# A streaming-encoder block with 32 experts: the turned products with v, and the weighted sum of SH2's weights moved to GpSimd

### What does this kernel compute?

```python
mod = silu(c) @ w_ada + b_ada                    # (1024) @ (1024 x 6144)
sh1, sc1, gt1, sh2, sc2, gt2 = split(mod, 6)
h = rmsnorm(x, g_pre_mix) * (1 + sc1) + sh1
z = h @ w_in                                     # cq, ckv, kr, qc, kc, vc
p = softmax(q @ k.T * scale + mask_or_bias)      # per head and block of 128 queries
o = concat(p_a @ v_a, p_b @ v_b) @ w_o
x = x + gt1 * rmsnorm(o, g_post_mix)
h = rmsnorm(x, g_pre_ffn) * (1 + sc2) + sh2
f = moe(h)          # top 4 of 32, clamped SwiGLU, w_gu 1024 x 2048 and w_down 1024 x 1024 each
x = x + gt2 * rmsnorm(f, g_post_ffn)
```

### Which lines change?

1. SH2's sum is made by GpSimd (eight multiplications and seven additions of 128x1024), started when it has prepared the biases `b3`. Its `ada_end` stands in the attention's first group on TensorE; the row is added by VectorE in the second. SC2 and GT2 move two groups later.
2. p is divided by its row sum ahead of the transposes: VectorE inverts the sums, GpSimd multiplies. The product with v is turned (v stationary, p moving), so it leaves PSUM as `oT`; `o_sb` and its 16 transposes are gone. Six buffers for p, four groups ahead.
3. The last unit of weights comes in two halves with a semaphore each; two of the filler matmuls' places near the end are gone.
4. At the end the multiplication with GT2 is made before the norm is known, in halves, and GpSimd's addition is gone.

```diff
+            w = ada_w(ada_at[SH2])
+            pool.wait_ge(S["silu"], 1)
+            for j in range(KC):
+                if j in ada_starts(SH2):
+                    pool.wait_ge(L["sh2"][j // 4], 16)
+                link(nc.gpsimd.tensor_scalar(w[:, j, :], w[:, j, :], rcc[:, j:j + 1], None, ALU.mult))
+                if j:
+                    link(nc.gpsimd.tensor_tensor(w[:, 0, :], w[:, 0, :], w[:, j, :], ALU.add))
+            nc.gpsimd.memset(small[:, 130:131], 0.0).then_inc(S["sums_far"], 1)
...
+            for i, (mixer, b, heads) in enumerate(GROUPS):
...
+                pool.wait_ge(S["inv_ok"], i + 1)
+                nc.gpsimd.tensor_tensor(p3, p3, sums_of(i).unsqueeze(2).to_broadcast([P, n, K]),
+                                        ALU.mult).then_inc(S["p_ok"], 1)
...
-            pe.wait_ge(S["q_sb"], 1)
-            pe.wait_ge(S["sums_ok"], 2)
-            ada_end(SH2, 3, 0)
...
+                if i == 0:
+                    pe.wait_ge(S["sums_far"], 1)
+                    ada_end(SH2, 7, QW)
...
-                  mm(ps[:, 4 + part % 2, h * VD:(h + 1) * VD], pT[:, i % 2, j * P:(j + 1) * P],
-                     vals[:, kb, h * VD:(h + 1) * VD], start=(kb == 0), stop=(kb == b))
+                  mm(ps[64 * (h % 2):64 * (h % 2) + 64, 4 + part % 2, (h // 2) * P:(h // 2 + 1) * P],
+                     vals[:, kb, h * VD:(h + 1) * VD], pT[:, i % 2, j * P:(j + 1) * P],
+                     start=(kb == 0), stop=(kb == b))
...
-                    if ends:
-                        keep_clock(1 + d, TR)
+                    if ends and d == 0:
+                        keep_clock(1, TR)
...
+                        if ends and (d, k) == (1, 2):
+                            pe.wait_ge(L["dn_end"], 16)
...
-            keep_clock(1, TR)
             total = pe.value_load(tab[0:1, T_J + E:T_J + E + 1], min_val=E, max_val=JOBS)
...
-            ada_sums(SH2)
             mod_row(2, GT1, 7, QW)
...
+            def inverse(i):
+                dve.wait_ge(S["exp_ok"], i + 1)
+                v.reciprocal(sums_of(i), sums_of(i)).then_inc(S["inv_ok"], 1)
...
+                v.tensor_tensor(out_sb[:, t, 512:D], ps[:, 2 * t + 1, :], bc[GT2][:, 512:D], ALU.mult).then_inc(
+                    S["u_far"], 1)
...
+                v.scalar_tensor_tensor(out_sb[:, t, :], out_sb[:, t, :], rstd[:, t:t + 1], xs[:, t, :],
+                                       ALU.mult, ALU.add).then_inc(S["res_ok"], 1)
```

More of the change, by code:

```diff
@@ L57 @@
 SC_BANK = [0, 1, 6]
+PB = 6
 GROUPS = []
@@ L111, in build @@
         b3 = sb("b3", [3 * E, 2 * F], BF16)
-        small = sb("small", [P, 136])
+        small = sb("small", [P, 136 + 4 * PB])
         ident = cst[:, C_ID:C_ID + P]
@@ L158, in build @@
         xn = take([P, TH, D], start=base_q)
-        s_sb = take([P, 3, 512], start=base_w)
-        p_sb = take([P, 3, 512], start=base_w + 1536)
-        pT = take([P, 2, 512], start=base_w + 3072)
+        p_sb = take([P, PB, 512], start=base_w)
+        pT = take([P, 2, 512], start=base_w + 512 * PB)
         assert base_w + 4096 <= base_q
-        o_sb = take([P, TH, D], start=base_q)
         b_gu_f = take([3 * E, 2 * F], start=base_qT)
@@ L224, in build, with sums_of @@
         ssq, rms, rstd = small[:, 44:52], small[:, 52:60], small[:, 60:68]
-        nmax = small[:, 68:80]
+        nmax = small[:, 136:136 + 4 * PB]
         rsum = small[:, 80:112]
-        rrec = small[:, 112:120]
         nb_neg = small[:, 120:122]
         gsum = small[:, 122:124]
+        def sums_of(i):
+            mixer, b, heads = GROUPS[i]
+            first = (2 * mixer + b) * HEADS + heads[0]
+            return rsum[:, first:first + heads[-1] - heads[0] + 1:heads[1] - heads[0]]
         ones = small[:, 128:129]
@@ L237, in build @@
             "x", "c", "cst", "bada", "gain", "gcol", "wq", "wkv", "relb", "bgu", "adaA", "adaB", "winA", "winQ", "winK",
-            "winV", "gt1", "wo", "sh2", "sc2", "gt2", "rows", f"bc{GT1}", f"bc{SH2}", f"bc{SC2}", f"bc{GT2}", "wr", "bd")}
+            "winV", "gt1", "wo", "sh2", "sc2", "gt2", "rows", f"bc{GT1}", f"bc{SH2}", f"bc{SC2}", f"bc{GT2}", "wr", "bd", "dn_end")}
         for n in ("adaA", "adaB", "gt1", "sh2", "sc2", "gt2"):
@@ L242, in build @@
         S = {n: sem(n) for n in (
-            "ones_ok", "sums_ok", "c_exp", "silu", "x_sq", "x_rms", "xn_ok", "xT_ps", "ada_ps", "mod_ok", "col_ps", "col_ok",
+            "ones_ok", "sums_ok", "sums_far", "c_exp", "silu", "x_sq", "x_rms", "xn_ok", "xT_ps", "ada_ps", "mod_ok", "col_ps", "col_ok",
             "hT_act", "hT_dve", "za_ps", "qc_ps", "kc_ps", "vc_ps", "qc_sb", "kc_sb", "vc_sb", "za_sb", "lat_sq", "lat_rms",
             "lat_n", "lat_ps", "lat_T", "q_ps", "kv_ps", "q_sb", "k_sb", "v_sb", "q_rot", "qk_ps", "qT_act", "qT_dve",
-            "b3_ok", "sc_ps", "sc_sb", "max_ok", "exp_ok", "pT_ps", "pT_act", "pT_dve", "pv_ps", "o_ok", "oT_ps", "oT_act",
-            "oT_dve", "wo_ps", "o_rms", "x1_ok", "x1_sq", "x1_rms", "h2_ok", "h2T_ps", "h2T_sb", "hb_ok", "hb_sub", "rows_clear",
+            "b3_ok", "sc_ps", "sc_sb", "max_ok", "exp_ok", "inv_ok", "p_ok", "pT_ps", "pT_act", "pT_dve", "pv_ps", "oT_sb",
+            "wo_ps", "o_rms", "x1_ok", "x1_sq", "x1_rms", "h2_ok", "h2T_ps", "h2T_sb", "hb_ok", "hb_sub", "rows_clear",
             "lg_ps", "g_exp", "gate_ok", "M_ok", "G_ok", "cnt_ps", "nb_ok", "end_ps", "je_ok", "row_ps", "tab_ok", "pos_ok", "GT_ps",
@@ L250, in build @@
             "sel_ok", "selG_ok", "gath_ps", "xg_ok", "gate_ps", "glu_ok", "comb_ps", "selT_ps", "selT_sb", "gm_ok", "sig_ok", "act_ok",
-            "actT_ps", "actT_sb", "y_sb", "f_rms", "res_mul", "res_sum", "res_ok", "stored")}
+            "actT_ps", "actT_sb", "y_sb", "f_rms", "sq_near", "sq_far", "u_far", "ssq_ok", "rstd_ok", "res_ok", "stored")}
         arrived = [sem(f"unit_arrived{u}") for u in range(RING)]
@@ L300, in load, with load_halves @@
             sp.dma_start(weights(m, u), src.rearrange("a p k n -> p (a k) n")).then_inc(arrived[place(m, u)], 16)
+        def load_halves(sp, e, m):
+            src = dn_v[e:e + 1, :, KC // 2:, :].rearrange("a p k n -> p (a k) n")
+            sp.dma_start(weights(m, UNITS - 1)[:, 0:2, :], src[:, 0:2, :]).then_inc(arrived[place(m, UNITS - 1)], 16)
+            sp.dma_start(weights(m, UNITS - 1)[:, 2:4, :], src[:, 2:4, :]).then_inc(L["dn_end"], 16)
         block = ctx.enter_context(nc.Block())
@@ L375, in follow @@
                     sp.wait_ge(used[u], jobs_done)
-                    load(sp, e + ahead, (m + ahead) % TURN, nu)
+                    if isinstance(e, int) and (e + ahead, nu) == (E - 1, UNITS - 1):
+                        load_halves(sp, E - 1, (m + ahead) % TURN)
+                    else:
+                        load(sp, e + ahead, (m + ahead) % TURN, nu)
             with sp.Fori(0, E // TURN) as turn:
@@ L382, in _ @@
             for t in range(TH):
-                sp.wait_ge(S["res_sum" if t == 0 else "res_ok"], 1)
+                sp.wait_ge(S["res_ok"], t + 1)
                 sp.dma_start(out_v[:, t, :], out_sb[:, t, :]).then_inc(S["stored"], 16)
@@ L415, in _, with row_out, row_spread @@
             nc.gpsimd.memset(small[:, 129:130], 0.0).then_inc(S["b3_ok"], 1)
-            for i, v in enumerate(SPREAD):
-                pool.wait_ge(S["mod_ok"], 3 + i)
[L420 to L424, removed]
+            w = ada_w(ada_at[SH2])
[7 more added lines that the diff above has]
+            nc.gpsimd.memset(small[:, 130:131], 0.0).then_inc(S["sums_far"], 1)
+            def row_out(i):
+                pool.wait_ge(S["mod_ok"], 3 + i)
+                pool.dma_start(rows_dram[i].rearrange("(g n) -> g n", g=4),
+                               mod[0:P:32, SPREAD[i], :]).then_inc(L["rows"], 16)
+            def row_spread(i):
+                pool.dma_start(bc[SPREAD[i]], rows_dram[i].partition_broadcast(P)).then_inc(L[f"bc{SPREAD[i]}"], 16)
+            row_out(0)
+            for i, (mixer, b, heads) in enumerate(GROUPS):
+                K, n = (b + 1) * P, len(heads)
+                p3 = p_sb[:, i % PB, :].rearrange("p (n k) -> p n k", n=n)
+                pool.wait_ge(S["inv_ok"], i + 1)
+                nc.gpsimd.tensor_tensor(p3, p3, sums_of(i).unsqueeze(2).to_broadcast([P, n, K]),
+                                        ALU.mult).then_inc(S["p_ok"], 1)
+                if i == 3:
+                    row_out(1)
+            row_out(2)
+            pool.wait_ge(L["rows"], 48)
+            pool.wait_ge(S["oT_sb"], 4)
+            for i in range(3):
+                row_spread(i)
+            row_out(3)
             pool.dma_start(wr, w_router[0].rearrange("(k p) n -> p k n", p=P)).then_inc(L["wr"], 16)
@@ L428, in _ @@
             pool.dma_start(bd, b_down[0]).then_inc(L["bd"], 16)
+            pool.wait_ge(L["rows"], 64)
+            row_spread(3)
             for t in range(TH):
@@ L439, in _ @@
                                             ALU.subtract).then_inc(S["hb_sub"], 1)
```

(112 more changed lines are left out.)

### What does the profiler show before the change?

How to read it: one execution, slowest core, us unless ns; L and a number is a source line. 1 busy time by engine, 2 the same in 40 slices (tenths; PEclk the granted TensorE clock), 3 DMA queues, 4 the chain that set the end, 5 groups by cost and what they waited for, 6 DMA issues and landing times.

```text
span 1182.2 us, 17674 instructions
## 1 busy us (share of the span) xinstructions
PE 967.1 (82%) x7002; PEld 397.7 (34%) x7003; DVE 259.0 (22%) x551; ACT 188.8 (16%) x338; POOL 42.7 (4%) x33
## 2 busy tenths in 40 slices
PE   4897998999998666666799987667778699889976
PEld 2574755433333121112233332112222233323322
DVE  1167534312111111111112111111111112112113
ACT  1102524111211111111112111111111111211112
POOL 1070012000000000000000000000000000000000
PEclk9998998799999898887999997888989999989998
DMA  9989557799999999999999999999999993999994
GB/s 349 349 301 363 209 221 291 288 416 367 419 418 418 418 418 418 418 418 418 418 419 418 418 418 417 417 418 417 419 418 417 417 417 124 419 418 419 418 416 198
DMA packets 83955, 448.51 MB, mean 379 GB/s; under 512 B 4340, under 2 KB 6460, under 8 KB 51068
## 3 DMA queue, kind: packets, MB, share of 16 engines
q1 hardware_dynamic: 82684, 445.77, 93.2%
q0 software_dynamic: 832, 2.39, 0.6%
q10 hardware_dynamic: 416, 0.00, 0.0%
HBM read 447.09 MB, written 1.06 MB: 379 GB/s over the span
## 4 chain that ended last, share of the span: by engine, by line
SPq 45%; PE 35%; DMA 11%; DVE 4%; issue 3%; ACT 1%; POOL 0%; DVEq 0%; ACTq 0%; POOLq 0%
SPq L300 43%; DMA mem<-in_w_gu_dram 9%; PE ps L795 8%; PE ps L817 4%; PE ps L773 4%; PE ps L507 2%; PE ps L608 2%; PE ps L813 2%; DMA mem<-in_w_in_dram 2%; PE ps L452 1%; PE ps L520 1%; PE ps L741 1%; PE ps L499 1%; PE ps L636 1%; PE ps L659 1%
## 5 line engine op out<-in xcount | busy, mean ns | idle before, releaser
L773 PE MATMUL ps<-mem 128*32 128x512 f32 x1472 | 212.4, 718 | 104.8 <-DMA mem<-in_w_gu_dram 104.8
L795 PE MATMUL ps<-mem 128*64 128x512 f32 x896 | 201.0, 602 | 23.6 <-DMA mem<-in_w_gu_dram 23.6
L773 PEld LDWEIGHTS ps<-mem 128*32 128x32 f32 x1472 | 45.5, 121 | 247.8 <-DMA mem<-in_w_gu_dram 159.0
L795 PEld LDWEIGHTS ps<-mem 128*64 128x64 f32 x896 | 64.7, 138 | 152.7 <-issue 112.5
L1299 DVE TENSOR_SCALAR mem<-ps 64x512 f32<-64x512 f32 x23 | 15.7, 683 | 453.2 <-PE ps L773 453.2
L1011 ACT ACTIVATE mem<-mem 128x512 f32<-128x512 f32 x37 | 23.3, 630 | 511.7 <-DVE mem L1299 315.0
L817 PE MATMUL ps<-mem 128*64 128x512 f32 x448 | 99.2, 595 | 4.3 <-DVE mem L1313 4.3
L813 PE MATMUL ps<-mem 128*32 128x512 f32 x736 | 86.4, 601 | 14.3 <-DVE mem L1313 9.3
L741 PE MATMUL ps<-mem 64*128 64x512 f32 x296 | 78.0, 647 | 0.0
L1304 DVE TENSOR_SCALAR mem<-ps 128x512 f32<-128x512 f32 x14 | 9.7, 692 | 282.0 <-PE ps L795 282.0
L685 PE MATMUL ps<-mem 128*128 128x64 bf16 x1824 | 67.9, 196 | 0.0
(11 more groups left out here) (208 smaller groups left out, 673.6 us busy)
## 6 DMA issues: line engine op xcount, KB each, us to landing
mem<-in_w_gu_dram SPq DMA_DIRECT2D x128, 2048.0 KB, 25.6
mem<-in_w_down_dram SPq DMA_DIRECT2D x64, 2048.0 KB, 30.6
mem<-in_w_ada_dram SPq DMA_DIRECT2D x11, 2048.0 KB, 16.7
mem<-in_w_in_dram SPq DMA_DIRECT2D x3, 2048.0 KB, 19.1
mem<-in_w_o_dram SPq DMA_DIRECT2D x1, 4096.0 KB, 22.5
mem<-in_w_ada_dram SPq DMA_DIRECT2D x2, 1024.0 KB, 18.7
mem<-rows POOLq DMA_DIRECT2D x4, 512.0 KB, 5.7
mem<-in_w_in_dram SPq DMA_DIRECT2D x1, 1664.0 KB, 20.0
```

Source lines behind the costliest of these rows:

```text
L773: last = mm(ps[FEW * g:FEW * g + FEW, GATE, :], xgT[:, kk * SLOT:kk * SLOT + FEW], weights(m, u)[:, k, 512 * g:512 * g + 512], start=False ...
L795: last = mm(ps[SLOT * g:SLOT * g + SLOT, GATE + bank, :], xgT[:, kk * SLOT:(kk + 1) * SLOT], weights(m, u)[:, k, bank * F + 512 * g:bank * ...
```

### How fast was the old version?

| what | value |
|---|---|
| median of 3 runs | 1182.06 us |
| the profiled execution, own time / span | 1184.16 us / 1182.2 us |
| mean granted TensorE clock | 0.931 of full |
| busy: PE, DVE, ACT, POOL | 967.1, 259.0, 188.8, 42.7 us |
| DMA | 448.51 MB, mean 379 GB/s |

### What did the forecast say?

From the experts on, the weights' stream was taken to bound the kernel. Front 9 us lost, attention 1.5 lost and 2 regained, tail 2.9 gained: near 5 us longer, so 1187 us, range 1175 to 1195 us.

### What happened to the run time?

Slower: a run takes 1.4% more time than it did.

The changed kernel took 1197.46 us in the median of 4 runs (1196.53 to 1200.59), the kernel before 1181.61 us beside it (1179.1 to 1183.44): a ratio of 1.0137, 95% interval 1.0113 to 1.0161. The profiled execution took 1196.53 us, its span is 1194.7 us.

A forecast was written before the change was run, and what follows sets the result against it.

The forecast's parts named there:

- bound by the weights' stream: Experts onward: the weights' stream sets the duration, so time won or lost before it shifts the end by as much.
- Slower: Whole kernel: near 5 us longer; chance 0.45 of slower by over 0.5%, 0.38 within 0.5%.
- 9 us lost before the k/v product: Front: GT1's row comes behind the small rotations, so the k/v product starts at 108 to 113 us, not 102.6.
- the strongest way to the other side: Front: GpSimd and VectorE hardly hinder each other on small operations; 7.5 us gained, 1171 us; faster by over 0.5%: 0.17.
- each of VectorE's small rotations waits for one whole GpSimd instruction: Front: kr's 12 small rotations, each with two SBUF inputs, alternate with GpSimd's instructions, up to 112 us.
- an estimated 1 us: GpSimd's sum of SH2: assumed time of one multiplication, beside 2.1 us for an addition.
- 112 us: Front: about when GpSimd's sum of SH2, started at 83 us, was expected to end.
- p's longer way: Attention: the inversion and GpSimd's multiplication lengthen the filling by about 1.5 us; in steady state they hide.
- the fillers and the shorter end: Tail: fillers of 1.99 us go, another filler gives 0.3 us, the shorter end 0.6 us: 2.9 us gained.
- the outputs' transposes: Attention: dropping these transposes and their waits gives back 2 us.

### Why was the prediction wrong?

**The main cause.** The kernel became slower mainly because the change moved TensorE's code by 33 instructions. In the new place TensorE fetches the loop over the experts anew in every turn: 93 instruction packets, not 19, and 5 to 10 us of standing at each of nine jumps back. With nine empty 1x1 products at the start of TensorE's program, which put the loop back to within two instructions of its old place and do nothing else, the changed kernel took 1182.9 us, a ratio of 1.0003 to the kernel before, where the change itself gave 1.0137. With 25 such products the kernel before became 0.95% slower.

**The step that failed.** The prediction took the expert stage to be bound by the weights' stream, so that it keeps its duration and only shifts by what is won or lost ahead of it. The stage took 951.4 us, not 939.7: 11.7 us for which the prediction had no term. It put 1187 us, 1175 to 1195; the measured 1197.46 us lies outside. Slower was right as a direction, but by luck: without the fetches the changed kernel is as fast as the kernel before. As far as the shift goes the step holds in the main: with the loop at its old place, putting SH2's sum back on VectorE brought the first expert 6.6 us earlier and the last gate/up unit 5.3 us.

**Why 75 us of waiting cost 12.** TensorE's waits ahead of the experts' first products that no semaphore ends ("issue") rose from 18.2 to 93.7 us, but its waits for weights fell from 128.4 to 58.1 us: most of the fetches lie in time in which the weights were not there yet. What was lost shows in the weights' own queue (q1: packets, MB, share), before, then changed, first from 300 to 940 us:

```profile
q1 hardware_dynamic: 45442, 267.44, 101.7%
...
q1 hardware_dynamic: 45029, 264.59, 100.9%
q8 instruction: 59, 0.97, 0.6%
```

and from 940 to 1060 us:

```profile
q1 hardware_dynamic: 6919, 41.48, 84.5%
...
q1 hardware_dynamic: 6753, 39.06, 80.0%
q8 instruction: 10, 0.16, 0.6%
```

At the 418 GB/s of the kernel before in the first stretch, the 2.85 MB and 2.42 MB that are missing are 6.8 and 5.8 us. In the second stretch TensorE is the slower side for a time. The rows are from tables by stretch of 40 us (busy of PE, PEld, DVE, ACT, POOL; clock, DMA share, GB/s), before, then changed:

```profile
960.00:1000.00 40.00, 39.41 (x281) 15.10 (x283) 5.50 (x13) 5.91 (x8) 0.00 (x0) 1.00 0.50 203
1000.00:1040.00 40.00, 35.51 (x346) 12.97 (x337) 11.35 (x27) 7.54 (x11) 0.00 (x0) 0.96 1.01 416
```
```profile
960.00:1000.00 40.00, 37.11 (x238) 14.46 (x235) 7.39 (x17) 4.46 (x7) 0.00 (x0) 1.00 0.68 279
1000.00:1040.00 40.00, 38.07 (x382) 15.90 (x380) 9.79 (x23) 7.50 (x11) 0.00 (x0) 1.00 0.72 287
```

Here experts with full blocks follow each other, and the weights' stream stops until TensorE has worked them off. Before, it was back at 416 GB/s for the whole of the second of these rows; in the changed kernel TensorE comes late and the stream stands for part of both. In the first stretch the stream hardly stands. Of its 2.85 MB, 0.70 MB are missing in the 40 us from 600 to 640 us; outside these the DMA engines are as busy as before, and the weights' share is smaller by about what the instruction packets take (from 300 to 600 us 101.1% and 0.6%, not 101.7%). So 4 to 5 us of the 11.7 seem to be the price of the packets themselves: 0.6% of 640 us are 3.8 us, and the other 2.15 MB are 5.1 us. That is an estimate from these rows; no run separates it from TensorE's standing.

**What the loop's place means.** The trace has 16.4 KB in a packet and 8.2 more packets in each of nine turns. By the built programs the loop has 1726 instructions. It starts at TensorE's instruction 2000 in the kernel before and at 2002 in the changed kernel with nine empty products, and neither fetches it again; it starts at 1967 in the changed kernel and at 2099 in the kernel before with 25 empty products, and both do. The Trainium skill ("Runtime: NRT & Kernel Launch", section "Instruction fetch mechanics") says that TensorE's instruction memory holds 128 KiB, or 2048 instructions, and is refilled in 16 KiB blocks of 256 instructions. The packets' size agrees. An estimate from these figures of the Trainium skill: the loop touches seven or eight such blocks by its place, and eight would leave no room beside them. The same section of the Trainium skill says that a taken branch whose target is not in the current window of two pages has to wait for a fetch. By that rule every jump back over this loop would be fetched, in each of the kernels; the kernel before has no instruction packet from 300 to 1100 us, and here the measurement decides. No run here measured the limit itself.

**The front: right in sign, wrong in both parts.** The prediction took 9 us lost before the k/v product. That product started 5.3 us earlier instead, at 97.28 us, and was 2.4 us shorter, which is what the prediction had given as the strongest way to the other side (7.5 us). The step that failed: that each of VectorE's small rotations waits for one whole GpSimd instruction, of whatever kind. Of the 24 rotations' operations four took longer than the 0.16 to 0.29 us of the others. Two of them met one of GpSimd's additions and ended with it (91.30 to 92.45 us beside an addition that ended at 92.42; 101.01 to 103.44 us beside one that ended at 103.29). The other two met the beginning of a multiplication and ended 1.1 and 1.4 us behind its start, and what came later in the same multiplication ran unhindered. The wide operations agree: of GT1's seven, those beside GpSimd's multiplications took 1.28 to 2.02 us, and all seven 17.38 us, not 15.91. In the changed kernel with nine empty products the same operations waited, for the same times.

**GpSimd's multiplication.** It was put at an estimated 1 us, from no row; most took 2.84 us for 128x1024, and most additions 2.34 us. So the sum ended at 125 us, not 112 us (and the prediction's own prices, eight times 1 and seven times 2.1 us from 83 us on, give 106 us). That p's first group queues behind this sum on GpSimd had no term in the prediction, which took 1.5 us for p's longer way: TensorE's next product after the scores started at 127.1 us, where it had been 118.6 us, after a wait of 12.2 us. With the sum put back on VectorE, and the loop at its old place, the kernel took 1175.2 us where it took 1182.9 us with the sum on GpSimd. The projection ended 6.4 us late in the changed kernel, where the prediction had put 8.5 us (9 + 1.5 - 2; with 2.9 us off for the tail its sum is 5.6 us, and it wrote near 5).

**Regained ahead of the experts.** Of these 6.4 us only 3.6 us were left at the first expert. The stage between them has TensorE at a granted clock of 0.50 for a while, and in the changed kernel the clock was back at full earlier: the 48 small gathers took 1.56 us, not 2.56. With nine empty products added to the changed kernel, and with SH2's sum back on VectorE besides, they took 1.56 us too; in the kernel before with 25 empty products they took 2.56 us. So the earlier return goes with the change and not with the code's place or with SH2's sum; what in the change brings it is not shown.

**The tail: right in its sum.** 2.9 us were put for the fillers and the shorter end; 2.8 us were gained (25.7 to 22.9 us behind the last gate/up unit), as the two halves of the last unit were there when TensorE came.

**Attention.** 1.5 us lost by the longer way of p and 2 us gained by the outputs' transposes gave a gain of 0.5 us. With the sum back on VectorE the first transposes came 2.0 us later than before the change (120.6, not 118.6 us) and the projection ended 1.2 us earlier. So between these two points the changed attention gains about 3 us, most of which the longer filling eats. How much of the 3 us is the turned product's is not separated: SC2 and GT2 moved in the same stretch.

### What carries over to other kernels?

Before believing that a stage with unchanged source is unchanged, look at its "issue" waits and at the count of instruction packets: a long loop can fall on either side of a limit by where its code starts, and a few dozen instructions ahead of it can decide. A kernel that is tuned with such a loop should be timed with one or two shifts, or else a change is judged by its luck. And whoever moves work to an idle engine has to ask what next stands in that engine's order: here a 42 us sum was put ahead of an operation that TensorE needs at once.

### What did the runs show of the hardware that was not expected?

- A loop on TensorE of 1726 instructions ran 800 us without one instruction packet, or fetched some eight packets of 16 KB in each turn and stood up to 10.6 us at the jump back, by its place alone.
- Where the weights' queue already fills the DMA engines, instruction packets go with fewer weights: from 300 to 600 us the changed kernel's 25 packets took 0.6% of the engines' time, and the weights' queue moved 124.22 MB where it had moved 125.33.
- GpSimd's multiplication by a column of scalars took 2.84 us for 128x1024 float32, more than its addition of two such tiles (2.34 us) and 3.7 times VectorE's 0.76 us for the same in the kernel before.
- VectorE's operations with two SBUF inputs waited for the end of a GpSimd addition (four small ones, in the traces of the changed kernel without and with the nine empty products, ended within 0.15 us of it), but beside a GpSimd multiplication of 2.84 us they were held only at its beginning and passed in the rest of it.
